# Attention heads unrolled between the matmuls of dense chunks, with the projections behind them reordered

**Trace summary.** How to read it: one execution, slowest core, us unless ns; L and a number is a source line. 1 busy time by engine, 2 the same in 40 slices (tenths; PEclk the granted TensorE clock), 3 DMA queues, 4 the chain that set the end, 5 groups by cost and what they waited for, 6 DMA issues and landing times.

```text
span 1295.2 us, 13399 instructions
## 1 busy us (share of the span) xinstructions
PE 1104.2 (85%) x4460; PEld 761.4 (59%) x4460; DVE 894.2 (69%) x974; ACT 634.2 (49%) x639; POOL 267.6 (21%) x227
## 2 busy tenths in 40 slices
PE   5798899888899999999854799999999999999960
PEld 2365568566687666678644556666666666666640
DVE  3868843367464333345596699999999999999957
ACT  3654232222322222332221477777777777777732
POOL 0331940010001000000460741111111111111210
PEclk8798989988999555589785699999999999999985
DMA  9767243153725500024623589999999999999933
GB/s 321 253 238 257 94 152 130 48 169 104 272 73 137 205 0 0 0 98 162 213 68 109 190 336 389 389 393 393 395 395 393 397 391 396 394 390 400 397 110 116
DMA packets 102661, 303.33 MB, mean 234 GB/s; under 512 B 10740, under 2 KB 10788, under 8 KB 102118
## 3 DMA queue, kind: packets, MB, share of 16 engines
q1 hardware_dynamic: 92888, 282.75, 58.6%
q0 software_dynamic: 9744, 20.19, 5.2%
HBM read 299.97 MB, written 14.73 MB: 243 GB/s over the span
## 4 chain that ended last, share of the span: by engine, by line
PE 59%; DVE 18%; DMA 7%; ACT 7%; issue 5%; POOL 4%; SPq 0%; ACTq 0%; POOLq 0%; DVEq 0%
PE banks L1968 9%; PE banks L1976 7%; PE banks L1964 7%; PE banks L1694 6%; PE banks L1700 6%; DVE w_lo L1566 6%; ACT w_hi L973 5%; PE banks L1696 4%; DMA w_raw<-in_w_in 3%; DVE w_lo L1061 3%; PE banks L1727 2%; PE banks L1957 2%; ACT w_hi L816 2%; PE banks L1983 1%; DMA w_raw<-in_w_ada 1%
## 5 line engine op out<-in xcount | busy, mean ns | idle before, releaser
L1566 DVE TENSOR_TENSOR w_lo<-w_raw,w_hi 128x2048 fp32r<-128x2048 f32 x157 | 361.3, 2318 | 36.8 <-ACT w_hi L973 36.8
L973 ACT ACTIVATE w_hi<-w_raw 128x2048 fp32r<-128x2048 f32 x157 | 295.5, 1903 | 0.2 <-issue 0.2
L1061 DVE TENSOR_TENSOR w_lo<-w_raw,w_hi 128x2048 fp32r<-128x2048 f32 x72 | 173.2, 2423 | 137.8 <-ACT w_hi L816 137.7
L816 ACT ACTIVATE w_hi<-w_raw 128x2048 fp32r<-128x2048 f32 x72 | 136.5, 1910 | 210.5 <-PE banks L1700 94.7
L1968 PE MATMUL banks<-w_lo,xT_item 128*128 128x512 f32 x512 | 150.5, 416 | 45.2 <-DVE w_lo L1566 45.2
L1964 PE MATMUL banks<-w_hi,xT_item 128*128 128x512 f32 x512 | 158.9, 433 | 4.2 <-ACT w_hi L973 2.8
L1694 PE MATMUL banks<-w_hi,h_hi 128*128 128x512 f32 x384 | 142.2, 411 | 13.1 <-ACT w_hi L816 12.6
L1968 PEld LDWEIGHTS banks<-w_lo,xT_item 128*128 128x128 f32 x512 | 93.5, 193 | 91.3 <-DVE w_lo L1566 73.1
L1964 PEld LDWEIGHTS banks<-w_hi,xT_item 128*128 128x128 f32 x512 | 96.0, 193 | 39.1 <-issue 14.3
L1976 PE MATMUL banks<-w_raw,hiddenT 128*128 128x512 f32 x248 | 111.4, 592 | 0.0
L1700 PE MATMUL banks<-w_lo,h_hi 128*128 128x512 f32 x384 | 108.2, 404 | 2.4 <-DVE w_lo L1061 2.4
(11 more groups left out here) (438 smaller groups left out, 1579.3 us busy)
## 6 DMA issues: line engine op xcount, KB each, us to landing
w_raw<-in_w_e_in SPq DMA_DIRECT2D x128, 1024.0 KB, 7.3
w_raw<-in_w_e_out SPq DMA_DIRECT2D x64, 1024.0 KB, 6.0
w_raw<-in_w_in SPq DMA_DIRECT2D x32, 1024.0 KB, 9.0
w_raw<-in_w_ada SPq DMA_DIRECT2D x24, 1024.0 KB, 7.2
bias_rows<-in_b_in SPq DMA_DIRECT2D x16, 256.0 KB, 4.8
w_raw<-in_w_ret_proj SPq DMA_DIRECT2D x4, 1024.0 KB, 17.2
w_raw<-in_w_fox_proj SPq DMA_DIRECT2D x4, 1024.0 KB, 18.8
w_raw<-in_w_o SPq DMA_DIRECT2D x4, 1024.0 KB, 5.1
```

The lines of the kernel that those rows point to most:

```text
L816: nc.scalar.activation(whi[n % NSPL][:], raw[n % NRAW][:], ACT.Copy).then_inc(hi_done, 1)
L973: nc.scalar.activation(whi[ss][:], raw[j][:], ACT.Copy).then_inc(hi_done, 1)
L1061: V.tensor_tensor(wlo[n % NSPL][:], raw[n % NRAW][:], whi[n % NSPL][:].bitcast(F32), ALU.subtract).then_inc(lo_done, 1)
L1566: V.tensor_tensor(wlo[ss][:], raw[j][:], whi[ss][:].bitcast(F32), ALU.subtract).then_inc(lo_done, 1)
```

**Old kernel.**

| | before |
|---|---|
| time, median of 3 runs | 1298.1 us (1297.53 to 1300.45) |
| profiled execution, own time | 1297.03 us |
| its span in the trace | 1295.2 us |
| granted TensorE clock, mean | 0.873 |
| TensorE busy | 1104.2 us (85%) |
| VectorE busy | 894.2 us (69%) |
| ScalarE busy | 634.2 us (49%) |
| GpSimd busy | 267.6 us (21%) |

**Reference program.**

```python
shift1, scale1, gate1, shift2, scale2, gate2 = split(silu(c) @ w_ada + b_ada)
h = x * (1 + scale1) + shift1
z = h @ w_in + b_in      # retention q | k | v | gate, FoX q | k | v | forget logits, merge gates A | B

# retention: 4 heads, 128 wide q and k, 256 wide v
y_ret = (silu(g) * GroupNorm_heads(Retention(rot(q), rot(k), v))) @ w_ret_proj

# FoX: 16 heads of 64
s = einsum('bqhd,bkhd->bhqk', q, k) * (FOX_HEAD_DIM ** -0.5)
bias = F_q.transpose(0, 2, 1)[:, :, :, None] - F_k.transpose(0, 2, 1)[:, :, None, :]   # F: running sums of log f
s = where(q_pos >= k_pos, s + bias, -inf)
o = einsum('bhqk,bkhd->bqhd', softmax(s), v)
y_fox = o.reshape(B, L, FOX_W) @ w_fox_proj

x = LN1(alpha * x + (1 + gate1) * ((sigmoid(z_gA) * y_ret + sigmoid(z_gB) * y_fox) @ w_o))
h = x * (1 + scale2) + shift2
x = LN2(alpha * x + (1 + gate2) * HierMoE(h))   # one group of 4, then two of its 8 experts
```

**Patch.** The attention loops become unrolled code. Six chunks (`fk1`, `fv1`, `ga0`, `ga1`, `gb0`, `gb1`) are cut into 12 pieces each, alternately the matmuls with the high part of a half for one row tile and those with the low part, and `fill` lays these 72 pieces into the 64 gaps between the four parts of each head. ScalarE and VectorE prepare the halves and empty the chunks between their steps for the heads. A head's q, k and v are read from where they lie, without staging copies; ScalarE alone copies the transposed probabilities, and the heads' output is written over q. Chunks `ga0` and `ga1` no longer come ahead of the retention projection, which follows three chunks after the retention; their gates are multiplied in later (`gate_ret`). The waits for the output of the retention states move behind the preparation of the forget terms on GpSimd. The last projections go by halves (`pf0` first half, `pf1` first half, `pf0` second half, ...), as do the transposes ahead of them.

```diff
-          "ada11", "rv1", "rg0", "rg1", "ga0", "ga1", "fq0", "fq1", "fk0", "fk1", "pr0", "pr1", "fv0", "fv1",
+          "ada11", "rv1", "rg0", "rg1", "fq0", "fk0", "fq1", "pr0", "pr1", "fv0", "fk1", "fv1", "ga0", "ga1",
           "gb0", "gb1", "pf0", "pf1", "wo0", "wo1"]
     CI = {n: c for c, n in enumerate(CH)}
+    SUBS = [(n, s) for n in CH[:-4] for s in range(2)]
+    SUBS += [("pf0", 0), ("pf1", 0), ("pf0", 1), ("pf1", 1), ("wo0", 0), ("wo1", 0), ("wo0", 1), ("wo1", 1)]
+    SI = {key: n for n, key in enumerate(SUBS)}
+    FILL = ("fk1", "fv1", "ga0", "ga1", "gb0", "gb1")
+    PIECES, GAPS = 12 * len(FILL), 4 * FH
...
-        pool.dma_start(o["p_s"][0, 0].rearrange("h k v -> k h v"), qT[:, :, 0:DV]).then_inc(ret_out, 16)
-        pool.dma_start(o["s_s"][0, 0].rearrange("h k v -> k h v"), s0[:]).then_inc(ret_out, 16)
-        pool.wait_ge(ret_out, 32)
...
-        def stage_k(h):
-            nc.gpsimd.tensor_copy(kst[:], kaug[:, :, bass.ds(h, 1), :].rearrange("p t a d -> p t (a d)")).then_inc(k_st, 1)
-
-        def stage_v(h):
-            nc.gpsimd.tensor_copy(vst[:], fv[:, :, bass.ds(h * DH, DH)]).then_inc(v_st, 1)
-
-        pool.wait_ge(cachek_in, 16)
-        stage_k(0)
         pool.wait_ge(evacuated, CI["fv1"] + 1)
...
-        with pool.Fori(1, FH - 1) as h:
-            pool.wait_ge(qk_tr, h + 1)
-            stage_k(h + 1)
-            pool.wait_ge(pv_ok, h)
-            stage_v(h)
-        pool.wait_ge(pv_ok, FH - 1)
-        stage_v(FH - 1)
...
-        chunk("ga0")
+        chunk("fq0")
...
-        chunk("ga1")
-        gate_fn("ga0", gate, ACT.Sigmoid)
-        chunk("fq0")
-        gate_fn("ga1", gate, ACT.Sigmoid)
+        sub_hi("fk0", 0)
         act.wait_ge(gn_var, 1)
         st(nc.scalar.activation(stats[:, 120:132], stats[:, 108:120], ACT.Sqrt), gn_std)
-        for n in ("fq1", "fk0", "fk1"):
-            chunk(n)
+        sub_hi("fk0", 1)
+        chunk("fq1")
+        chunk("pr0")
         split_hi("ret", retH)
-        for n in ("pr0", "pr1", "fv0", "fv1"):
-            chunk(n)
-        hi(2 * CI["gb0"])
-        act.wait_ge(aug_ready, 2)
-        act.wait_ge(used, 2 * CI["pr1"] + 2)
-
-        def stage_q(h):
-            nc.scalar.activation(qst[:], qaug[:, :, bass.ds(h, 1), :].rearrange("p t a d -> p t (a d)"), ACT.Copy,
-                                 scale=DH ** -0.5).then_inc(q_st, 1)
+        chunk("pr1")
+        chunk("fv0")
 
         def copy_q(h):
-            act.wait_ge(qk_tr, h + 1)
-            nc.scalar.activation(qTh[:], bank[0][0:DH + 2, 0:T], ACT.Copy).then_inc(qT_cp, 1)
+
+            b, _, f, d = use[("qT", h)]
+            act.wait_ge(*f)
+            nc.scalar.activation(qTh[:], b[0:DH + 2, 0:T], ACT.Copy, scale=DH ** -0.5).then_inc(d[0], 1)
 
         def exponentials(h):
+
+            b, bd = use[("fs", h)][0], use[("ds", h)][0]
             act.wait_ge(maxed, h + 1)
-            nc.scalar.activation(pr[:, 0, 0:P], bank[2][:, 0:P], ACT.Exp, bias=nmax[:, 0:1], accum_out=psums[:, 0:1])
-            nc.scalar.activation(pr[:, 1, :], bank[2][:, P:384], ACT.Exp, bias=nmax[:, 1:2], accum_out=psums[:, 1:2])
-            nc.scalar.activation(pr[0:DEC, 2, 0:192], bank[3][0:DEC, 0:192], ACT.Exp, bias=nmax[0:DEC, 2:3],
-                                 accum_out=psums[0:DEC, 2:3]).then_inc(exped, 1)
+            nc.scalar.activation(pr[0:DEC, 2, 0:192], bd[0:DEC, 0:192], ACT.Exp, bias=nmax[0:DEC, 2:3], accum_out=psums[0:DEC, 2:3])
+            nc.scalar.activation(pr[:, 0, 0:P], b[:, 0:P], ACT.Exp, bias=nmax[:, 0:1], accum_out=psums[:, 0:1])
+            nc.scalar.activation(pr[:, 1, :], b[:, P:384], ACT.Exp, bias=nmax[:, 1:2], accum_out=psums[:, 1:2]).then_inc(exped, 1)
 
         def copy_p(h):
-            act.wait_ge(p_tr, h + 1)
-            nc.scalar.activation(prT[:, 0:256], bank[4][:, 0:256], ACT.Copy).then_inc(pT_a, 1)
-
-        stage_q(0)
+
+            b, _, f, d = use[("pT", h)]
+            act.wait_ge(*f)
+            nc.scalar.activation(prT[:, 0:448], b[:, 0:448], ACT.Copy)
+            nc.scalar.activation(prT[0:DEC, 448:512], b[0:DEC, 448:512], ACT.Copy).then_inc(d[0], 1)
+
         copy_q(0)
-        stage_q(1)
+        sub_hi("fk1", 0)
+        sub_hi("fk1", 1)
         exponentials(0)
-        copy_q(1)
-        stage_q(2)
-        copy_p(0)
-        with act.Fori(1, FH - 2) as h:
-            exponentials(h)
+        HI_AT = {1: ("fv1", 0), 2: ("fv1", 1), 4: ("ga0", 0), 5: ("ga0", 1), 6: ("ga1", 0), 8: ("ga1", 1), 9: ("gb0", 0),
+                 10: ("gb0", 1), 12: ("gb1", 0), 13: ("gb1", 1), 14: ("pf0", 0)}
+        for h in range(FH - 1):
             copy_q(h + 1)
-            stage_q(h + 2)
             copy_p(h)
-        exponentials(FH - 2)
-        copy_q(FH - 1)
-        copy_p(FH - 2)
-        exponentials(FH - 1)
+            exponentials(h + 1)
+            if h in HI_AT:
+                sub_hi(*HI_AT[h])
+            if h == 9:
+                gate_fn("ga0", gate_b, ACT.Sigmoid)
+            if h == 11:
+                gate_fn("ga1", gate_b, ACT.Sigmoid)
+            if h == 14:
+                gate_fn("gb0", gate_b, ACT.Sigmoid)
         copy_p(FH - 1)
...
-            dve.wait_ge(gact, 4 + 4)
             dve.wait_ge(evacuated, CI[name])
             for t in range(2):
                 b, d = filled_of((name, t))
-                st(V.tensor_tensor(gate[:, t, cols], b[:, :], gate[:, t, cols], ALU.mult), d)
-            sample_sum(name)
-            st(V.tensor_tensor(gate[0:DEC, 2, cols], low_s[:], gate[0:DEC, 2, cols], ALU.mult), evacuated)
+                st(V.tensor_copy(gate[:, t, cols], b[:, :]), d)
+            b, d = filled_of((name, 2))
+            st(V.tensor_copy(low_s[:], b[DEC:P, :]))
+            st.settle()
+            st(V.tensor_tensor(gate[0:DEC, 2, cols], b[0:DEC, :], low_s[:], ALU.add), evacuated)
+
+        def gate_ret(name, count):
+
+            cols = slice(512 * int(name[2]), 512 * int(name[2]) + 512)
+            dve.wait_ge(gact, count)
+            st(V.tensor_tensor(gate[:, 0:2, cols], gate[:, 0:2, cols], gate_b[:, 0:2, cols], ALU.mult))
+            st(V.tensor_tensor(gate[0:DEC, 2, cols], gate[0:DEC, 2, cols], gate_b[0:DEC, 2, cols], ALU.mult))
...
         def copy_k(h):
-            dve.wait_ge(qk_tr, h + 1)
-            V.tensor_copy(kTh[:], bank[1][0:DH + 2, 0:T + PAST]).then_inc(kT_cp, 1)
+
+            b, _, f, d = use[("kT", h)]
+            dve.wait_ge(*f)
+            V.tensor_copy(kTh[:], b[0:DH + 2, 0:T + PAST]).then_inc(d[0], 1)
 
         def maxima(h):
+
+            b, bd = use[("fs", h)][0], use[("ds", h)][0]
             dve.wait_ge(scored, h + 1)
-            V.tensor_reduce(nmax[:, 0:1], bank[2][:, 0:P], AX.X, ALU.max, negate=True)
-            V.tensor_reduce(nmax[:, 1:2], bank[2][:, P:384], AX.X, ALU.max, negate=True)
-            V.tensor_reduce(nmax[0:DEC, 2:3], bank[3][0:DEC, 0:192], AX.X, ALU.max, negate=True).then_inc(maxed, 1)
-
-        def copy_p(h, first=False):
+            V.tensor_reduce(nmax[0:DEC, 2:3], bd[0:DEC, 0:192], AX.X, ALU.max, negate=True)
+            V.tensor_reduce(nmax[:, 0:1], b[:, 0:P], AX.X, ALU.max, negate=True)
+            V.tensor_reduce(nmax[:, 1:2], b[:, P:384], AX.X, ALU.max, negate=True).then_inc(maxed, 1)
+
+        def inverse(h):
+
             dve.wait_ge(exped, h + 1)
-            if not first:
+            if h:
                 dve.wait_ge(o_ok, h)
-            V.reciprocal(pinv[:], psums[:]).then_inc(r_fox, 1)
-            dve.wait_ge(p_tr, h + 1)
-            V.tensor_copy(prT[:, 256:448], bank[6][:, 0:192])
-            V.tensor_copy(prT[0:DEC, 448:512], bank[6][0:DEC, 192:SEQ]).then_inc(pT_d, 1)
+            st(V.reciprocal(pinv[:], psums[:]))
+            st.settle()
 
         def head_out(h):
-            dve.wait_ge(pv_ok, h + 1)
-            dve.wait_ge(r_fox, h + 1)
+
+            b, _, f, d = use[("fo", h)]
+            dve.wait_ge(*f)
             for t in range(3):
                 rows = P if t < 2 else DEC
-                ins = V.tensor_scalar(fox_o[t][0:rows, bass.ds(h * DH, DH)],
-                                      bank[5][0:rows, DH * t:DH * t + DH], pinv[0:rows, t:t + 1], None, ALU.mult)
-            ins.then_inc(o_ok, 1)
+                ins = V.tensor_scalar(fox_pair[0:rows, t, h // 2, DH * (h % 2):DH * (h % 2) + DH], b[0:rows, DH * t:DH * t + DH], pinv[0:rows, t:t + 1],
+                                      None, ALU.mult)
+            ins.then_inc(d[0], 1)
 
         copy_k(0)
+        sub_lo("fk1", 0)
+        dve.wait_ge(aug_ready, 2)
         maxima(0)
-        copy_k(1)
-        copy_p(0, True)
-        maxima(1)
-        head_out(0)
-        with dve.Fori(1, FH - 1) as h:
+        sub_lo("fk1", 1)
+        evac_z("fv0")
+        LO_AT = {1: ("fv1", 0), 2: ("fv1", 1), 4: ("ga0", 0), 5: ("ga0", 1), 6: ("ga1", 0), 8: ("ga1", 1), 9: ("gb0", 0),
+                 10: ("gb0", 1), 12: ("gb1", 0), 13: ("gb1", 1), 14: ("pf0", 0)}
+        EVAC_AT = {2: "fk1", 5: "fv1", 7: "ga0", 10: "ga1", 13: "gb0"}
```

(282 more changed lines are left out.)

117 lines of the change are left out of this document (41 added, 76 removed).

**Estimate beforehand.** The prediction took the attention stage to be bounded by TensorE at half clock. A gain of 57 us from full clock plus 6 from halved projections, less 15, made 48 us, so 1250 us, range 1222 to 1288.

**After the run.** Faster: a run takes 4.9% less time than it did.

The changed kernel takes 1234.07 us (median of 4 runs, 1232.62 to 1236.36), against 1297.82 us of the kernel before in the same runs: a ratio of 0.951, interval 0.949 to 0.953. That is 63.7 us less. The profiled execution has a span of 1230.9 us, against 1295.2.

The account below looks back on a forecast made before the run.

Parts of the forecast that it names:

- A head shrinks from 8.27 to 5.0 us at full clock, worth 57 us with the FoX transposes: Attention loop: full clock brings sixteen heads from 132 to 80 us, FoX transposes to 4.4; 140.8 us become about 84.
- The ratio 0.60: Attention stage: the same 24 transposes took 4.45 us at full clock and 7.40 at half; used to scale a head.
- The mixture might be granted half clock and lose 80 us: Attention loop with chunk pieces: half clock doubles the chunks' 87 us, heads gain nothing, about 1377 us; slower given 0.10.
- VectorE's double duty and the group norm's shorter cover cost 15 us: VectorE serves heads and chunks in one order, and group norm hides behind three dense chunks, not five: 15 us lost.
- The last projections by halves hide 6 us: Last projections, behind the attention: working them by halves should hide about 6 us more.
- the forecast's 48 us: Whole kernel: total predicted gain, 57 + 6 - 15 = 48 us, giving 1250 us.
- its two terms for the attention and the stages ahead of it, 57 less 15: Gain of 57 us from heads and FoX transposes at full clock, less 15 for VectorE's waits and group norm.

**Why the prediction was right in direction and came out 16 us short.**

The forecast was 1250 us, from 1298; the kernel takes 1234.1 us, 63.7 us less than the 1297.8 of the kernel before.

The main cause of the gain is TensorE's clock in the attention stage. That stage, apart from its dense chunks, fell from 142.5 to 92.6 us, 49.8 of the 63.7 us. In the loop before, the granted clock was 0.50 (1.2 GHz) though TensorE was busy 20.00 of 20 us; with dense pieces between the parts of the heads it was 1.00 (2.4 GHz) nearly throughout. With all pieces taken out of the loop again, and everything else as changed, the clock fell to 0.50 from the second head on, a head took 8.50 us, and the kernel 1284.8 us, 50.7 more. With two useless 512-column matmuls in each gap instead the clock was 1.00, a head took 7.19 us, and the kernel 1266.6 us: 18.2 us less for more work. Shorter chains between the engines can't explain that, nor can hidden waits by themselves: TensorE's waits for the exponentials in the loop were 6.2 us in all without the useless matmuls.

Step by step:

- *A head shrinks from 8.27 to 5.0 us at full clock, worth 57 us with the FoX transposes.* The mechanism is right, the size a little high: a head takes 5.5 us of the stage, and the stage gave 49.8 us. The ratio 0.60 came from transposes (7.40 to 4.45 us), while a head's share also holds waits (TensorE stood idle for 5.8 us from the first head to the end of the FoX projections); 5.5 against 8.27 is 0.67.
- *The mixture might be granted half clock and lose 80 us.* It wasn't: 1.00 in every 20 us window of the stage but one (0.91).
- *VectorE's double duty and the group norm's shorter cover cost 15 us.* This is the step that failed. In the attention stage TensorE's longest waits for VectorE are two of 1.4 us behind evacuations, and all its waits there, the 5.8 us above, are already inside the 49.8. The stage between the retention heads and the transposes of its output, where a loss was forecast, gave 20.5 us: apart from chunks it fell from 20.6 to 0.2 us. The chain before shows why: chunk after chunk was emptied, then the weight queue sent a bias row that waited for that, then the weights behind it, landing 8 to 14 us later. The forecast read the number of chunks there as cover, when the chain has four turns there of a loop that held TensorE up. In the kernel before, sending weights ahead of the bias row cut these five chunks from 95.3 to 77.6 us. In the changed kernel, undoing this alone left the stage at 45.0 us and the kernel at 1237.1 us, not told apart from 1234.1; one turn of the loop came back further ahead, where TensorE then stood idle for 3.83 us before the retention heads and not 1.34. So something else in the change frees the stage as well, most likely the new order of the chunks; that the new order alone does it in the kernel before was not tried.
- *Nothing was said of the time ahead of the retention heads.* It got 8.5 us longer. The retention there waits for a 4 KB store of the log forgets, and TensorE with it, 9.5 us instead of 2.5. GpSimd issues this store 2.2 us later than before, and so 1.55 us behind two 1 MB transfers of weights instead of 0.82 us ahead of them; it lands after 8.20 us, not 3.40. The kernel before with weights first showed the same (issued 1.77 us behind them, landing after 8.61 us, 10.1 us of wait). In the changed kernel with the bias row first again the store was issued 1.07 us ahead of the weights, landed after 6.22 us, and the wait was 5.1. Issuing the group norm's loads later didn't help (1234.6 us). That the place behind the weights makes the store late is read from these traces and not from a run that moves the store alone; nor was it tried why GpSimd comes later, though one of its rotary steps took 3.67 us and not 1.27 in both kernels with weights first. The Trainium skill, in "Trainium Kernel Development and Optimization", section Key Constraints, says that transfers issued from different queues run on the same 16 engines and interleave; this trace agrees, with 8.20 against 3.40 us for the same store.
- *The last projections by halves hide 6 us.* The forecast took this from no row. On TensorE it held: the output projection ended 36.0 us behind the FoX projections, not 44.0. But VectorE then waited 6.7 us for GpSimd's work on the modulation rows, whose load had landed 16.29 us after its issue. The stretch to the LayerNorm's transposes stayed at 59 to 60 us. With that load issued earlier the kernel took 1228.4 us, 5.7 less.

In sum: 49.8 and 4.6 us in and just ahead of the attention, 20.5 from the freed weight stream, less 8.5 ahead of the retention and 2.1 at the end, is 64.3 us, the difference of the two spans. That the forecast's 48 us came as near as it did is partly luck: its two terms for the attention and the stages ahead of it, 57 less 15, were 33 us short of the 74.9 measured there, and 17 us of this were hidden by the halves' 6 us, which became a loss of 0.8, and by losses of 8.5 and 1.3 us that it didn't have.

**What to carry to other kernels.**

A stage that is busy all the time at half clock can be cheaper with more work in it: look at the granted clock beside the busy share, and lay independent dense matmuls between its small ones. When chunks are moved away from a stage, read in the chain what ends its waits before counting them as cover: work that hides a wait and work that brings one look alike in a list. And a small store that somebody waits for can land much later when it is issued just behind large loads, even from another queue (8.20 us against 3.40 here); after a change of the order of transfers, look for it at the next semaphore that a store releases.

**What the runs showed of the hardware that was not expected.**

A busy TensorE doesn't get the full clock by that alone. In the loop of the kernel before it was busy 100 of 100 us (440 to 540 us) at a granted clock of 0.50. In the head loop without pieces it was busy 19.1 of 20 us, waited 6.2 us in all over 14 heads, and stayed at 0.50 to the loop's end; the fall came after a first head at full clock and 1.29 us of standing idle. With two 512-column matmuls in each gap the same loop stayed at 1.00, with 0.16 us of standing idle at that place. The Trainium skill, "TensorE: Matmul & The Clock Gate", section Loop structure matters more than you think, puts a lost clock down to long waits between matmuls. The fall behind the 1.29 us may be such a case, but the kernel before stayed at 0.50 with no idle time of TensorE in its trace from 440 to 540 us, so there the measurement decides.

The retention heads ran at 1.00 in the changed kernel's profiled execution and at 0.50 from 220 us on in that of the kernel with the bias row first, where the two differ in no instruction of that stage on TensorE. What differs is the time just ahead: TensorE stood idle for 3.83 us in the second and for 1.34 us in the first. With one trace of each, that this wait tipped the clock is likely but not shown.
